# Order of the value tiles in the projection tasks of a dilated attention stage

## The edit

In layer 0 each query or key item may now be followed by a value chunk, so that the chunks are spread evenly over the items. The norm of an item stands in the next task, whichever that is. The task "dec s" stood beside the third value chunk from the end and is now a task of its own behind all chunks, directly ahead of "dec p". In layer 1 (`G.isA` false) the chunks still follow all items; "dec s" moves there in the same way for the groups that compute keys and values.

```diff
-    for x in range(nq):
-        t = [("project", G, (x, ring("qk", G.qn + x)))]
-        if x >= AH:
-            t += normed(x - AH)
-        out.append(t)
-    pending = list(range(max(nq - AH, 0), nq))
-    for c, (t0, ng) in enumerate(vchunks):
+    def values(c):
+        t0, ng = vchunks[c]
         rows = []
         for j, cnt, i0, r in G.left_rows(t0, ng):
             rows.append((j, cnt, i0, r, counts["m"]))
             counts["m"] += 1
-        t = [("v", G, (c, t0, ng, rows, ring("v", G.vn + c)))]
+        return ("v", G, (c, t0, ng, rows, ring("v", G.vn + c)))
+
+    first = 0 if G.isA else nq
+    order = [("qk", x) for x in range(first)]
+    nv = len(vchunks)
+    for i, x in enumerate(range(first, nq)):
+        order.append(("qk", x))
+        if G.isA:
+            order += [("v", c) for c in range(i * nv // nq, (i + 1) * nv // nq)]
+    if not G.isA:
+        order += [("v", c) for c in range(nv)]
+    pending = []
+    for kind, x in order:
+        if kind == "qk":
+            t = [("project", G, (x, ring("qk", G.qn + x)))]
+        else:
+            t = [values(x)]
         if pending:
             t += normed(pending.pop(0))
-        if c == len(vchunks) - 3:
-            t.append(("dec", G, ("s", ring("ds", *G.key))))
+        if kind == "qk":
+            pending.append(x)
         out.append(t)
+    if G.do_kv:
+        out.append([("dec", G, ("s", ring("ds", *G.key)))])
     while pending:
         out.append(normed(pending.pop(0)))
```

## What the kernel has to compute

```python
qkv = einsum('ntd,dc->ntc', h, w_in).reshape(N, T, 3, 3, 16, 64)
q = rms_norm(qkv[:, :, :, 0], q_gain)
k = rms_norm(qkv[:, :, :, 1], k_gain)
v = qkv[:, :, :, 2]
for g, (window, dil) in enumerate(((128, 1), (512, 4), (2048, 16))):
    # position t reads t - dil*j, j = 0..window/dil, with ALiBi
    o, lse = dilated_group_prompt(q[:, :, g], k[:, :, g], v[:, :, g], dil, window // dil, slopes)
x += out_proj(merge_by_denominator(outs, lses), w_out)
```

## Baseline

| what | value |
|---|---|
| time, median of 3 runs | 3656.02 us |
| profiled execution: its own time | 3648.84 us |
| profiled execution: span of the slowest core (core 3) | 3647.3 us |
| 0 to 60 us (input norm, start) | TensorE busy 17.45 of 60 us |
| 60 to 1600 us (first attention and what follows it) | TensorE busy 1217.95, VectorE 970.92, ScalarE 890.25 of 1540 us; granted TensorE clock 0.90 |
| TensorE, whole span | 2852.7 us busy, 78% |
| one query projection (L582, 8 matmuls of 128x512) | 1.89 us at full clock |
| one scaling of a query tile (L771, two halves) | 2.2 us on VectorE |

### One profiled run, no edit

How to read it: one execution, slowest core, us unless ns; L and a number is a source line. 1 busy time by engine, 2 the same in 40 slices (tenths; PEclk the granted TensorE clock), 3 DMA queues, 4 the chain that set the end, 5 groups by cost and what they waited for, 6 DMA issues and landing times.

```text
span 3647.3 us, 63475 instructions; the slowest of 8 cores (3545.0 to 3647.3 us)
## 1 busy us (share of the span) xinstructions
PE 2852.7 (78%) x22592; PEld 1820.4 (50%) x22592; DVE 1501.6 (41%) x2786; ACT 1487.4 (41%) x2783; POOL 669.4 (18%) x741
## 2 busy tenths in 40 slices
PE   3787878878796884799999665566656988988887
PEld 1455645656564653344444233332554666666665
DVE  4576767667675763422222444353340111111111
ACT  4566666666666662211011257482211222222222
POOL 0111101101110100011111010000014444444442
PEclk6899998989898997899999786777778999999998
DMA  5554644364444524666867284303239999999995
GB/s 201 78 91 77 98 70 85 67 91 91 78 76 79 85 52 111 118 71 67 101 73 86 35 105 73 50 18 77 76 130 306 288 278 287 270 285 283 266 259 116
DMA packets 228367, 469.50 MB, mean 129 GB/s; under 512 B 97344, under 2 KB 146624, under 8 KB 218464
## 3 DMA queue, kind: packets, MB, share of 16 engines
q0 software_dynamic: 152064, 385.40, 52.9%
q1 hardware_dynamic: 76000, 80.04, 7.1%
HBM read 536.23 MB, written 138.33 MB: 185 GB/s over the span
## 4 chain that ended last, share of the span: by engine, by line
PE 59%; ACT 12%; issue 10%; DVE 9%; DMA 8%; another core or an unknown queue 1%; ACTq 0%; DVEq 0%; POOL 0%; SPq 0%; POOLq 0%
PE t_ps L1526 13%; PE t_ps L1108 9%; PE t_ps L582 8%; PE t_ps L598 7%; PE t_ps L1539 6%; PE t_ps L1120 4%; PE t_ps L1007 3%; DMA t_OTd<-t_R 3%; DVE a_qz_u L771 3%; ACT a_sd_u L688 2%; PE t_ps L231 2%; DMA t_OTd<-a_ob_u 2%; ACT a_et_u L712 2%; ACT a_sd_u L690 1%
## 5 line engine op out<-in xcount | busy, mean ns | idle before, releaser
L582 PE MATMUL t_ps<-t_R,a_w_u 128*128 128x512 bf16 (+2 forms) x2240 | 512.0, 375 | 154.5 <-DVE a_qz_u L771 130.9
L1526 PE MATMUL t_ps<-t_R,e_gu_u 128*128 128x256 bf16 x4224 | 514.2, 283 | 104.8 <-issue 97.5
L1526 PEld LDWEIGHTS t_ps<-t_R,e_gu_u 128*128 128x128 bf16 x4224 | 423.8, 101 | 197.9 <-issue 133.1
L1580 DVE TENSOR_TENSOR t_R<-t_R,t_ps 128x256 bf16<-128x256 f32 x264 | 107.8, 420 | 801.4 <-ACT t_R L1562 672.5
L582 PEld LDWEIGHTS t_ps<-t_R,a_w_u 128*128 128x128 bf16 x2240 | 210.6, 102 | 382.3 <-issue 226.5
L712 ACT ACTIVATE a_et_u<-t_ps 128x512 bf16<-128x512 f32 x536 | 308.4, 587 | 78.6 <-PE t_ps L614 71.5
L1108 PE MATMUL t_ps<-f_h_u,f_wgu_u 128*128 128x512 bf16 (+1 forms) x1760 | 327.8, 349 | 3.9 <-ACT f_sd_u L222 3.9
L598 PE MATMUL t_ps<-a_w_u,t_R 128*128 128x128 bf16 x4608 | 300.6, 224 | 28.6 <-DVE a_kf_u L783 14.9
L598 PEld LDWEIGHTS t_ps<-a_w_u,t_R 128*128 128x128 bf16 x4608 | 287.9, 125 | 38.3 <-issue 37.8
L771 DVE SCALAR_TENSOR_TENSOR a_qz_u<-t_ps,t_pvec,a_sd_u 64x512 bf16<-64x512 f32 (+2 forms) x320 | 256.9, 803 | 107.7 <-ACT a_sd_u L690 101.4
L835 DVE TENSOR_TENSOR a_et_u<-a_et_u,a_eb_u 128x512 bf16<-128x512 bf16 x520 | 275.9, 542 | 55.3 <-ACT a_et_u L712 50.0
(11 more groups left out here) (204 smaller groups left out, 4035.5 us busy)
## 6 DMA issues: line engine op xcount, KB each, us to landing
t_wgu_b<-w_gu_moe POOLq DMA_DIRECT2D x88, 512.0 KB, 13.7
t_wd_b<-w_down_moe POOLq DMA_DIRECT2D x16, 1408.0 KB, 23.9
a_w_u<-w_in_a POOLq DMA_DIRECT2D x72, 256.0 KB, 5.9
p_xt_u<-xin SPq DMA_DIRECT2D x8, 2048.0 KB, 9.8
a_kc_u<-cak POOLq DMA_DIRECT2D x24, 512.0 KB, 9.1
a_vc_u<-cav POOLq DMA_DIRECT2D x24, 512.0 KB, 11.8
f_wgu_u<-w_gu_dense POOLq DMA_DIRECT2D x44, 256.0 KB, 8.0
o_ot_u<-t_OTd SPq DMA_DIRECT2D x8, 1024.0 KB, 8.2
```

Source lines behind the costliest of these rows:

```text
L582: i = e.e.matmul(RB[rn % 3][:, 0:n], lhsT=w[:, s, j, k, :], rhs=hsrc[:, k, col0 + c0:col0 + c0 + n], start=(k == 0), stop=(k == KC - 1))
L1526: i = e.e.matmul(bank[:, h * 256:(h + 1) * 256], lhsT=gu[:, k % 2, j, (h * 8 + kk) * 128:(h * 8 + kk + 1) * 128], rhs=hT[:, k % 2, kk, :], ...
```

## Timing with the edit

Change in run time: +4.1%.

| | before | after |
|---|---|---|
| time, median of 4 runs each | 3659.04 us (3639.8 to 3673.72) | 3824.82 us (3782.04 to 3932.81) |
| ratio to before | 1 | 1.0413, interval 1.0353 to 1.0473 |
| profiled execution: its own time, span of its slowest core | 3648.84, 3647.3 us | 3838.06, 3836.5 us |
| span of core 3 in it | 3647.3 us | 3761.1 us |
| core 3, from the first to the last "dec p" of the first attention | 1241.2 us | 1375.9 us |

The change made the kernel 4.1% slower, 151 us of 3659. Of the traces I read core 3 on both sides, the core whose rows stand above. The first attention grew by 134.7 us there: 72 us more waiting and 63 us more busy time, for the same matmuls. In the mean of all eight cores it grew from 1224 to 1378 us, by 154 us, so the loss lies in this stage.

The account below looks back on a forecast made before the run. In the first attention the limit was taken to alternate: VectorE while query tiles are projected, TensorE during value chunks. Waits returned, 61 us, less a new 24 us wait gave 37 us, plus a little clock: 3616 us, range 3570 to 3655 us.

Parts of the forecast that it names:

- VectorE's work is the limit while query tiles are projected: First attention, query stretches: VectorE busy 4.88 of 5 us with TensorE at 2.65, so query scalings could have TensorE work beside them.
- two thirds of 92 us of waits come back: TensorE's query-stretch waits, 130.9 + 21.7 us less 61 us for the store, are 92 us; 61 us expected back.
- the waits for the store of finished rows stay, 61 us: Once in each of 8 head pairs VectorE waits 7.63 us before a "fin" product; the transfer sets it: 61 us stay.
- the new wait ahead of "dec p": Group's end: last key norm and "dec s", some 2.3 us, against about 1.4 us of TensorE work; 24 us over 24 groups.
- a little clock back: Where stalls shorten, a little TensorE clock was to come back; no separate size given, forecast total 3616 us.
- Its strongest way to the other side, 3681 us,: Group's end stalls 2.5 us or more, 60 us in all; query waits, tied to the store, give only 35 us.

## Review

### Why the prediction was wrong

Forecast were 3616 us, 1% faster; measured were 4.1% slower. The main cause is the number of PSUM banks through which projected tiles pass. There are three, used in turn, and a query tile keeps its bank until it is normed and scaled: one projected at 928.39 us in the trace freed it at 938.67 us. Any task, a value chunk too, must wait until the tile three tasks earlier is done. With a fourth bank in both kernels, taken from the scores, the change costs 1.4% (ratios 1.0078 and 0.9936 to the kernel before) instead of 4.1%: 2.7 points, about 100 us, go with it. Not all of it need be the three banks' share, since the score bank that was given up made the kernel before slower in its stride-1 groups (39.6 to 43.3 us in one of them), by 20 us in all.

- **The prediction held that VectorE's work is the limit while query tiles are projected, so that value chunks beside them would run for nothing and two thirds of 92 us of waits come back. This step failed.** It was read from one window of 5 us with VectorE 4.88 us busy. In that window VectorE was catching up: right ahead of it one product had taken 4.71 us instead of 0.42 us. Over a whole query stretch VectorE was 84% busy before, 4.3 us of its 13.87 us being the surplus of that one product, and 72% after. The limit was the time of three tasks against the time for which a tile holds its bank: in the kernel before, unmixed, the fourth bank took TensorE's waits behind the query scaling from 130.9 to 5.4 us, and a stride-16 group from 60.0 to 53.7 us, with VectorE's work unchanged (of the 130.9 us, 53.5 us in seven long waits are the store's and only moved to the rows of the norm's sum).

  In such a stretch an added chunk is no filling. It takes one of the three places. The hold itself did not grow (query tiles of stride-16 groups held a bank for 10.0 us before and 9.7 us after, in the mean), and a third of it, 3.2 us, is the time that three banks allow for each task. In a stride-16 group three chunks lengthened the query stretch by 3.7 us each and five the key stretch by 3.0 each, and each chunk that left the end, where TensorE had been the limit, gave back 2.0. With the norm put ahead of the chunks, and the group's end as in the change, the loss fell from 4.1% to 2.0%; the projections' waits fell from 125.7 to 40.4 us, those of the norm's sum rose from 29.4 to 139.9 us, and the hold was only 0.1 to 0.5 us shorter, so by what way half of the loss went is not shown.

  The Trainium skill, in "Perfetto Trace Analysis", section "Optimization Strategy", says that where the most-contended engine changes over time, interleaving the regimes may improve performance; with three banks the measurement here says otherwise, 4.1% slower. The same section reads a gap that keeps coming back on the engine that should be saturated as a possible sign that SBUF or PSUM is short for the next tile. There the trace agrees: 88 waits of projections behind the query scaling, none over 2.8 us.
- **It held that the waits for the store of finished rows stay, 61 us.** This missed without harm: on core 3 waits of over 4 us inside the attention (the start left out) fell from seven with 53.5 us to four with 22.8 us. VectorE's own wait for the store fell from 58.2 to 28.5 us; that the slower groups gave the store more time is the likely reason.
- **It sized the new wait ahead of "dec p", the last task of a group, at 1 us in each of 24 groups, 24 us.** The mechanism was right and the size was off: 2.0 us each, 48.6 us in all. The sum of the chain had left out an accumulation of 1.07 us that stood in VectorE's queue between the last key tile and "dec s". The new end of the group alone, without mixing, cost 0.7% (27 us), near the 24 us forecast only because not all of the doubled wait reached the end; "dec s" moved alone cost 0.6%. Of the 1.4% that stay between the two kernels with four banks, some 52 us, the wait at "dec p" has 56.4 us of TensorE's rows; that it is the cause of the rest is read from these rows, not isolated.
- **It expected a little clock back.** The opposite came: the granted clock over the attention fell from 0.93 to 0.88, and TensorE was busy for 63 us more with the same work. How much of the time that cost is open. Matmuls added at the wait ahead of "dec p" brought the clock behind it from 0.69 to 0.95, put "dec p" off by 44 us in all, and the kernel took 1.0449 instead of 1.0413 of the time before, 13 us more, with intervals of about 20 us on both. That would leave some 30 us as given back by the clock; on core 3, whose first attention grew by 40 us, it is 4 us. It stays open.
- **Its strongest way to the other side, 3681 us,** named the group's end and query waits that do not shrink. It had no term for waits that grow, since it did not ask which bank a chunk needs and when that bank comes free.

The parts do not add up. The end alone costs 0.7%; mixing all but the last three chunks, with the old end, costs 0.4% (1.004); both with all chunks mixed cost 4.1%. In the second of these a stride-16 group had two chunks in the query stretch instead of three, and took no longer than before (60.6 against 61.3 us, means of all cores). So three banks do not make all mixing dear. The change with everything mixed and the old end was not run, so how the 2.7 points divide over the last chunks mixed stays open.

### What to carry to other kernels

Before independent work is put between tiles that go through a ring of buffers, work out how long a tile holds its buffer, from the first write to the last read, queues included, and compare it with the time of as many tasks as there are buffers. If the hold is the longer, the ring is the limit: work that passes through the same ring tends to be added to the time. Here another buffer brought it down. How much the ring bears has to be tried: without the last three chunks of each group the mix cost 0.4%, inside the noise, with all of them and the new end 4.1%. A busy share near 1 in one short window does not show that an engine is the limit; take the stretch as a whole, look at how long each instruction took against its usual time, and ask which wait ends last there.

### What the runs showed of the hardware that had not been expected

Behind waits of TensorE of 2.0 us in the mean its clock was lower. In the 7 us that begin 0.5 us after the start of dec p's last matmuls the granted clock was 1.00 in all 24 groups before and 0.69 in the mean after (0.50 to 0.83), with a wait ahead of it in each (core 3). With matmuls added there it was 0.95 again. The two levels are 2.4 and 1.2 GHz, and 32 matmuls of a value chunk took 2.17 us at the one and 3.43 us at the other. The Trainium skill, in "TensorE: Matmul & The Clock Gate", section "Wait — 56ns, not 53.3ns?", gives 106.7 ns from start to start for 128 columns at 1.2 GHz; 32 of them are 3.41 us, and the trace agrees.

A mean of 0.69 over 7 us leaves out 2.2 us of work at the full rate, 52 us in 24 groups, by estimate, and that is the most that the lower clock can cost in these stretches. The run with matmuls added at the wait gives 4 us by one core's trace and some 30 us by the ratios, so it does not settle it.

A product on VectorE (two bf16 inputs, 128x512) took 4.71 us instead of the usual 0.42 us in seven stride-16 groups of the kernel before. Each time a copy of 3.77 us on GpSimd ran inside it, from 0.66 us behind the product's start to 0.3 us ahead of its end. That the copy held it up is read from the times alone; no run here moved the copy.
